# Attention and experts in one block, a fixed first unit, five narrow widths in halves, no transposes of empty blocks

## The diff under test

Most lines of the diff only move to another indentation, as the phases no longer open a block each; those are left out here, and so are the renamings of semaphores (arrays with one semaphore per head or per half become single ones that count on).

```diff
-NARROW = (96, 112)
-WIDTHS = NARROW + tuple(range(P, UNIT + 1, 8))
+NARROW = (96, 104, 112, 120, 128)
+WIDTHS = NARROW + tuple(range(P + 8, UNIT + 1, 8))
...
# phase_b, SyncE: weights of expert 0 while the last tile is under way
+            if tile.last:
+                sp.wait_ge(sc_mm, HEADS * TILES)
+                sp.wait_ge(qz_v, 2 * TILES)
+                sp.wait_ge(yb_p, TILES)
+                first_weights((0, 1))
+                sp.wait_ge(av_mm, HEADS * TILES)
+                first_weights((2, 3))
...
+            if tile.last:
+                biases()
+                sp.wait_ge(pr_mm, 2 * TILES)
+                first_weights((4, 5))
...
-            sp.wait_ge(tab_v, 1)
-            sp.wait_ge(m.idx_in, 16)
-            e = field_of(sp, m, 0, 0, E - 1)
-            for i in range(2):
-                expert_weights(sp, m, d, i, e).then_inc(m.c_w[i], 16)
...
# phase_b, GpSimd
+        nc.clear_and_free_semaphores(m.done_sems)
...
-            pool.wait_ge(tab_v, 1)
-            slots_of(nc, m, d, 0, 16)
-            gather(nc, m, d, 0)
+        pool.wait_ge(x3_out, 16 * TILES)
+        pool.dma_start(m.idx[:], d.slots[0:UNIT, :].rearrange("(b p) c -> p b c", p=P)).then_inc(m.idx_in, 16)
+        pool.wait_ge(m.idx_in, 16)
+        for b in range(UB):
+            rows_of(nc, m, d, b)
...
# phase_b, VectorE: the sort key of unit 0 becomes 0, it stays first
+        nc.vector.scalar_tensor_tensor(key, m.row[:], 1.0, key, ALU.is_ge, ALU.mult)
...
# phase_c, TensorE
-            def turn_x(q, u1, n=4):
-                for k in range(n):
-                    last = nc.tensor.transpose(trp[:, q % 2, k * P:(k + 1) * P],
-                                               xg[:, q // 2, ((q % 2) * 4 + k) * P:((q % 2) * 4 + k + 1) * P], m.ident[:])
+        def turn_x(q, u1, n=P):
+            for k in range(4):
+                last = nc.tensor.transpose(trp[:, q % 2, k * P:k * P + n],
+                                           xg[0:n, q // 2, ((q % 2) * 4 + k) * P:((q % 2) * 4 + k + 1) * P], m.ident[0:n, 0:n])
...
             def turn_last(u1):
+            last = pe.snap(last_width, min_val=0, max_val=len(WIDTHS) - 1)
                 pe.wait_ge(yT_a[KD - 1], u1)
-                for b in range(UB):
-                    pe.wait_ge(y_v[2 * b], u1)
-                    turn_y(2 * b + 1)
+            pe.wait_ge(y_v[0], u1)
+            turn_y(1)
+            pe.wait_ge(y_v[2], u1)
+            with pe.If(last < WIDTHS.index(P) + 1):
+                pe.sem_inc(y_tr[3], 1)
+            with pe.Else():
+                turn_y(3)
...
-                return ((0, P),) if n >= P else ((0, HALF), (HALF, HALF))
+            return ((0, P),) if n > P else ((0, HALF), (HALF, HALF))
...
-                if n <= P:
+            with pe.If(next_width < WIDTHS.index(P + HALF) + 1):
                     with pe.If(next_width < WIDTHS.index(P) + 1):
-                        turn_x(2, u1, 1)
-                        turn_x(3, u1, 1)
+                    pe.sem_inc(x_tr[2], 1)
+                    pe.sem_inc(x_tr[3], 1)
+                with pe.Else():
+                    turn_x(2, u1, HALF)
+                    turn_x(3, u1, HALF)
...
-                turn_y(2, 4 if n > P else 1)
+            if n > P:
+                turn_y(2)
+            else:
+                pe.sem_inc(y_tr[2], 1)
...
# the code of the first unit's width is entered once before the first rows are transposed
+        nc.switch_bb("first_rows", parent=entry)
+        first_rows()
+        pe.reg_mov(turned, 1)
+        pe.br("any_width")
+        nc.switch_bb("any_width", parent=entry)
+        go((), 0, "any")
             for c, n in enumerate(WIDTHS):
                 with nc.body(f"width{c}", parent=entry, valid_engines=[pe.engine]):
+                pe.br_lt(turned, 1, on_true="first_rows", on_false=f"unit{c}")
+                nc.switch_bb(f"unit{c}")
...
# build
-    for phase in (phase_a, phase_b, phase_c):
+    for phases in ((phase_a,), (phase_b, phase_c)):
...
-        nc.all_engine_barrier()
-        nc.clear_and_free_semaphores(sems)
-        nc.all_engine_barrier()
+        m.done_sems = sems
+    nc.clear_and_free_semaphores(m.done_sems)
```

More of the change, by code:

```diff
@@ new lines, in _ @@
+    @block.sync
+    def _(sp):
+        for b in range(2):
+            sp.dma_start(m.xin[b][:], d.mem[b * P:(b + 1) * P, :]).then_inc(mem_in[b], 16)
+        with nc.allow_non_contiguous_dma(reason="a gain to a partition"):
+            sp.dma_start(m.g_mem[:], d.norm_mem_g.rearrange("(k p) -> p k", p=P)).then_inc(g_mem_in, 16)
+        for half in range(2):
+            at = slice(half * D_X, (half + 1) * D_X)
+            sp.dma_start(m.w_xkv[:, :, at], d.w_xkv[:, at].rearrange("(k p) n -> p k n", p=P)).then_inc(wxkv_in[half], 16)
+        with nc.allow_non_contiguous_dma(reason="gains, one value to a partition"):
+            for tile, src in ((m.g_mix, d.norm_mix_g), (m.g_x, d.norm_xattn_g),
+                              (m.g_ffn, d.norm_ffn_g), (m.g_a, d.out_norm_a_g), (m.g_b, d.out_norm_b_g),
+                              (m.g_xq, d.xq_norm_g), (m.g_xk, d.xk_norm_g)):
+                sp.dma_start(tile[:], src.rearrange("(k p) -> p k", p=P)).then_inc(gains, 16)
+            for h in range(2):
+                at = slice(h * HEAD, (h + 1) * HEAD)
+                sp.dma_start(m.g_q[at, :], d.q_norm_g.rearrange("(p a) -> p a", a=1)).then_inc(gains, 16)
+                sp.dma_start(m.g_k[at, :], d.k_norm_g.rearrange("(p a) -> p a", a=1)).then_inc(gains, 16)
+            for j in range(CONV_W):
+                sp.dma_start(m.conv_w[:, j, :], d.conv_w[j].rearrange("(c p) -> p c", p=P)).then_inc(gains, 16)
+        for i, (a, b) in enumerate(IN_PARTS):
+            sp.dma_start(m.w_in[:, :, a:b], d.w_in[:, a:b].rearrange("(k p) n -> p k n", p=P)).then_inc(win_in[i], 16)
+            if i == 0:
+                sp.wait_ge(m_tr, MT)
+                sp.wait_ge(m_sq, MT)
+                for b in range(2):
+                    sp.dma_start(m.xin[b][:], rows(d.x, b)).then_inc(x_in[b], 16)
+        with sp.Fori(0, TILES // 2 - 1) as i:
+            for b in range(2):
+                seen = sp.snap(2 * i + (b + 1))
+                sp.wait_ge(x_tr, seen)
+                sp.dma_start(m.xin[b][:], rows(d.x, 2 * i + (b + 2))).then_inc(x_in[b], 16)
@@ new lines, in _, with mean, stage, scores @@
+    @block.vector
+    def _(dve):
+        def mean(ap, n):
+            return nc.vector.tensor_scalar(ap, ap, 1.0 / n, EPS, ALU.mult, ALU.add)
+        def stage(i, tile):
+            if not tile.first:
+                dve.wait_ge(sc_mm, nth(tile, 4 * i + 3) - HEADS)
+            for odd in range(2):
+                at = slice(odd * HEAD, (odd + 1) * HEAD)
+                last = nc.vector.tensor_copy(
+                    qz[at, 4 * i:4 * i + 4].rearrange("p (j two) t -> p j two t", two=2)[:, :, odd, :],
+                    m.qT[at, 2 * i:2 * i + 2, rows(tile)])
+            last.then_inc(qz_v, 1)
+        def scores(h, tile):
+            dve.wait_ge(sc_mm, nth(tile, h))
+            if isinstance(tile.t, int) and tile.t == 2 and h == 0:
+                dve.wait_ge(bias_in[1], 16)
+                nc.vector.memset(bias[CHUNK:P, :, 0:CHUNK], NEG)
+                dve.drain()
+            heads_upto(dve, at_mm, tile, h - 1)
+            dve.sem_inc(met_v, 1)
+            nc.vector.tensor_tensor_reduce(p[h % 2][:, 0:tile.bands * P], ps[:, 0:tile.bands * P],
+                                           bias[:, h, WINDOW - tile.bands * P:], 1.0, -3e38, ALU.add, ALU.max,
+                                           nm[:, h:h + 1])
+            dve.drain()
+            nc.vector.tensor_scalar(nm[:, h:h + 1], nm[:, h:h + 1], -1.0, None, ALU.mult).then_inc(sc_v, 1)
+        def values(h, tile):
+            dve.wait_ge(ex_a, nth(tile, h))
+            nc.vector.reciprocal(rs[:, h:h + 1], rs[:, h:h + 1])
+            dve.drain()
+            dve.wait_ge(av_mm, nth(tile, h))
+            if h == 0:
+                after(dve, ta_mm, tile)
+            nc.vector.tensor_scalar(o[:, h * HEAD:(h + 1) * HEAD], po[:, (h % 2) * HEAD:(h % 2 + 1) * HEAD],
+                                    rs[:, h:h + 1], None, ALU.mult).then_inc(o_v, 1)
+        def norm_a(i, tile):
+            dve.wait_ge(sqa_a, tile.n)
+            mean(ssa, D_ATT).then_inc(msa_v, 1)
+        def scale_a(i, tile):
+            dve.wait_ge(pwa_p, tile.n)
+            nc.vector.tensor_scalar(o[:], o[:], pw[:, 0:1], None, ALU.mult).then_inc(ya_v, 1)
+        def turn_a(i, tile):
+            dve.wait_ge(ta_mm, tile.n)
+            for k in range(CS):
+                last = nc.vector.tensor_scalar(yaT[:, k, :], ptp[:, k * P:(k + 1) * P], m.g_a[:, k:k + 1], None, ALU.mult)
+            last.then_inc(yaT_v, 1)
+        def project_a(c, tile):
+            dve.wait_ge(pr_mm, part(tile, c))
+            dve.wait_ge(x_in, tile.n * 16)
+            at = slice(c * 512, (c + 1) * 512)
```

(216 more changed lines are left out.)

1839 lines of the change are left out of this document (800 added, 1039 removed).

## The program it belongs to

```python
def _clamped_swiglu(gu):
    g = jnp.minimum(gu[..., ::2], SWIGLU_LIMIT)
    lin = jnp.clip(gu[..., 1::2], -SWIGLU_LIMIT, SWIGLU_LIMIT)
    return g * jax.nn.sigmoid(SWIGLU_ALPHA * g) * (lin + 1.0)
...
    logits = (hf @ w_router) + b_router
    top_val, top_idx = lax.top_k(logits, TOP_K)       # 4 of 32
    gates = jax.nn.softmax(top_val, axis=-1)
...
        xb = hf[tok]                                  # the rows of one expert, (n, 1024)
        act = _clamped_swiglu(xb @ w_gate_up[e] + b_gate_up[e])   # 1024 x 2048
        return act @ w_down[e] + b_down[e]                        # 1024 x 1024
...
    out = zeros.at[sorted_tok].add(sorted_gate[:, None] * y_sorted)
...
        x = x + y @ w_out[l]
        x = x + _memory_xattn(_rmsnorm(x, norm_xattn_g[l]), mem, ...)
        x = x + _moe(_rmsnorm(x, norm_ffn_g[l]), ...)
```

## Baseline

| | |
|---|---|
| time, median of 3 runs | 2553.64 us (2543.1 to 2558.45) |
| the profiled execution | 2542.42 us, span 2540.9 us |
| TensorE busy | 2390.6 us, 94% |
| VectorE, ScalarE, GpSimd busy | 37%, 23%, 11% |
| mean DMA rate over the span | 197 GB/s |
| gate and up matmuls, busy | 975.4 us |
| down matmuls, busy | 492.6 us |
| granted TensorE clock, mean | 0.977 |

### Profiler output for the unedited kernel

The page is one execution under the profiler, slowest core; times in us unless marked ns, Lnnn a source line. Parts: engine busy times, 40 slices in busy tenths (PEclk is TensorE's granted clock), DMA queues, the critical chain, the costliest instruction groups (busy, mean ns, idle before and its releaser), DMA issues.

```text
span 2540.9 us, 55393 instructions
## 1 busy us (share of the span) xinstructions
PE 2390.6 (94%) x22689; PEld 2079.6 (82%) x22690; DVE 929.7 (37%) x2550; ACT 590.2 (23%) x1425; POOL 268.3 (11%) x328
## 2 busy tenths in 40 slices
PE   7999996899999739999999999999999999999997
PEld 4768674455555429999999999999999999999997
DVE  1333232344444324445444434334333333332221
ACT  2111111234333212332222221221222111111111
POOL 0000001011111111111111111011011100000000
PEclk9999997999999869999999999999999999999998
DMA  8500004100100149999999988888877776666630
GB/s 310 63 13 17 0 1 173 62 34 34 43 34 34 57 144 371 370 374 367 342 341 328 315 293 292 282 291 287 276 269 258 266 265 232 225 228 224 216 122 16
DMA packets 239901, 499.84 MB, mean 197 GB/s; under 512 B 16768, under 2 KB 19352, under 8 KB 239792
## 3 DMA queue, kind: packets, MB, share of 16 engines
q1 hardware_dynamic: 223568, 452.90, 49.5%
q0 software_dynamic: 16224, 45.34, 8.8%
HBM read 460.58 MB, written 33.42 MB: 194 GB/s over the span
## 4 chain that ended last, share of the span: by engine, by line
PE 61%; issue 1%; DVE 0%; POOL 0%; DVEq 0%; POOLq 0%; ACT 0%; ACTq 0%
PE c_gu L1528 38%; PE c_gu L1548 19%; PE c_y L1502 2%; PE c_tr L1495 2%; POOL out L1435 0%; DVE c_gu L1654 0%; DVE xT L1659 0%; DVEq L1412 0%; DVE y L1667 0%; ACT yT L1647 0%; POOLq L111 0%; POOLq L104 0%; DVEq L1677 0%; ACTq L1647 0%; POOLq L1453 0%
## 5 line engine op out<-in xcount | busy, mean ns | idle before, releaser
L1528 PE MATMUL c_gu<-xT,w 128*64 128x96 f32 (+10 forms) x11264 | 975.4, 274 | 24.6 <-issue 24.6
L1528 PEld LDWEIGHTS c_gu<-xT,w 128*64 128x64 f32 (+1 forms) x11264 | 964.8, 165 | 30.8 <-issue 30.5
L1548 PE MATMUL c_gu<-aT,w 128*64 128x96 f32 (+10 forms) x5632 | 492.6, 273 | 0.3 <-issue 0.2
L1548 PEld LDWEIGHTS c_gu<-aT,w 128*64 128x64 f32 (+1 forms) x5632 | 477.0, 161 | 6.8 <-issue 4.6
L1642 ACT ACTIVATE sg<-g 128x256 f32<-128x256 f32 x256 | 106.7, 417 | 872.8 <-DVE g L1682 872.8
L1667 DVE TENSOR_SCALAR y<-c_y,cur 128x512 f32<-128x512 f32 x128 | 93.2, 749 | 530.8 <-PE c_y L1502 530.3
L1682 DVE TENSOR_SCALAR g<-c_gu,bg 128x256 f32<-128x256 f32 x256 | 123.8, 484 | 405.2 <-PE c_gu L1528 398.0
L1647 ACT ACTIVATE yT<-c_gu,bd 128x256 f32<-128x256 f32 x256 | 121.5, 474 | 332.2 <-PE c_gu L1548 332.2
L388 PE MATMUL a_cv<-hT,w_in_sb 128*128 128x128 f32 x1536 | 175.8, 277 | 1.3 <-DVE hT L547 1.3
L388 PEld LDWEIGHTS a_cv<-hT,w_in_sb 128*128 128x128 f32 x1536 | 174.5, 194 | 1.7 <-DVE hT L547 1.7
L126 POOL DMA_INDIRECT xg<-h_rows,idx x66 | 63.4, 961 | 841.0 <-PE c_tr L1495 816.1
(11 more groups left out here) (268 smaller groups left out, 1756.9 us busy)
## 6 DMA issues: line engine op xcount, KB each, us to landing
w<-in_w_gate_up SPq DMA_DIRECT2D x128, 2048.0 KB, 9.5
w<-in_w_down SPq DMA_DIRECT2D x64, 2048.0 KB, 9.0
xin<-in_x SPq DMA_DIRECT2D x16, 512.0 KB, 14.6
w_in_sb<-in_w_in SPq DMA_DIRECT2D x1, 6144.0 KB, 17.8
w_xkv_sb<-in_w_xkv SPq DMA_DIRECT2D x2, 2048.0 KB, 13.9
w_in_sb<-in_w_in SPq DMA_DIRECT2D x1, 4096.0 KB, 30.1
w_out_sb<-in_w_out SPq DMA_DIRECT2D x1, 4096.0 KB, 25.7
xin<-xin SPq DMA_DIRECT2D x8, 512.0 KB, 2.9
```

The costliest lines, as they stand in the source:

```text
L1528: last = nc.tensor.matmul(gup[at:at + m_, j % 4, half * UNIT:half * UNIT + n], w[i][:, k, c + 2 * at + half:c + 2 * (at + m_):2], xT[:, k, ...
L1548: last = nc.tensor.matmul(gup[at:at + m_, i % 4, 0:n], w[s_][:, k, c + at:c + at + m_], aT[:, k, 0:n], start=(k == 0), stop=(k == FS - 1))
```

## A guess before measuring

The prediction took TensorE to bound the expert stage, and the chain of table, gather and barrier the hand-over. It summed 12 + 3 + 27 + 18 - 5 = 55 us, from 2553.6 to 2498 us, range 2476 to 2518.

## Timing with the edit

New time over old: 0.9896, so faster.

The kernel after takes 2525.77 us (median of 4 runs, 2524.29 to 2527.4) against 2554.22 us before (4 runs, 2543.1 to 2558.45). The ratio is 0.9896, with a 95% interval of 0.9871 to 0.9922: faster by about 27 us, half of the 55 forecast. The time lies 8 us above the upper end of the forecast range, 2518 us.

What follows compares the result with a forecast made beforehand.

Steps and rivals of the forecast that it cites:

- the widths: Expert stage, narrow units: finer width classes multiplied in halves shorten gate and down matmuls, 27 us together.
- Hand-over: Between attention and experts: without barrier and table lookup, transposes some 6 us earlier and instruction wait mostly gone, 12 us.
- Fewer barriers and clears elsewhere: At the other ends of the phases: fewer clears and barriers save 3 us.
- Transposes: Expert units: dropped transposes save about 0.9 us in each of 17 narrow units, 0.3 in ten wide ones, 18 us.
- Costs: Expert stage: jump back among the widths and register sums of the counting semaphores lose 5 us.
- the jump back after the fixed first unit: Expert 0 first means TensorE jumps back among the widths afterwards, costing 4 us.
- the sums in registers: Register sums of the counting semaphores cost 1 us.
- The strongest way to the other side: New bodies in halves: code fetched beside weights stalls TensorE 6 us in most of seventeen narrow units; time about 2560 us.

## Looking back

### Why the prediction was right in direction and twice too large

**The main cause.** The kernel became about 27 us faster (ratio 0.9896) because empty transposes were left out, 14.7 us, and because the hand-over from attention to the experts, from the table of units to the first gate matmul, became 11.4 us shorter. The step that failed is the widths. The forecast held the five narrow widths in halves for its largest term, at 27 us, and the units of the traces show 7. With the old widths put back alone the kernel took 2532.3 us, 8 us more by the ratios (6.5 by the medians). The kernel before with the new widths alone took 2538.9 us, 11 us less than before by the medians and 14 by the ratio. Other costs of the change added 3.1 us in the stretch of the narrow units.

These terms give 14.7 + 11.4 + 6.8 - 3.1 = 29.8 us, where the forecast had 55: 20 us less from the widths, 3 less from the transposes, 3 less from barriers elsewhere and about 1 more from the two others together. The trace of after is 27.0 us shorter than that of an execution of the kernel before at 2553.1 us (spans of 2524.5 and 2551.5 us). The rest lies in two stretches: up to the table after was 2.6 us ahead, which is within what two executions of the unchanged kernel differ by there, and from the first unit at 144 to the end it was 5.4 us behind (744.9 us against 739.5). That last stretch took 737.6 to 744.9 us in the five traces of kernels with attention and experts in one block and 736.0 to 739.5 in the three traces without it. In the first 6 us of the unit at 232 the granted clock was 0.50 or 0.51 in three of the five, 0.72 in one and 1.00 in one, and 1.00 in all three without. That the change costs some us there is not excluded, and no run isolates it.

**Hand-over: forecast 12 us, measured 11.4.** From the writing of the table to the first gate matmul 26.9 us became 15.5. The forecast expected transposes 6 us earlier, without barrier and table lookup, and hardly any wait for instructions. Both show in the trace: transposes start 9.7 us after the table instead of 16.1, and the wait of 5.5 us for instructions ahead of the gate is gone. No run takes the barrier or the early entry into the first body out alone. What the forecast didn't see is how much of the gain hangs on when the first unit's weights are loaded. With them loaded only from 916 us on, the stretch took 24.4 us and the kernel 2536.2 us: beside the stream of 12 MB the read of indices held the gather up by 7.0 us instead of 1.7. That the early stream slows the end of attention doesn't show: the table came at 933.7 us with late weights and at 930.8 with early ones.

**Fewer barriers and clears elsewhere: forecast 3 us, measured none.** The first attention matmul is at 421.24 us after and at 421.09 us in the execution of before at 2553.1 us. From the last transposes to the end of the span it is 16.4 us, and was 15.95. The wait ahead of attention did fall from 9.76 to 8.70 us, but that phase starts where it did.

**Widths: forecast 27 us, measured 7 in the units.** Of the six units of up to 112 rows three fell to 104, as assumed, where a unit between others of its width takes 37.9 us instead of 40.4. That was to give 7 us and gave 4.6 (242.7 to 238.1 us), as the first entry into the new body (the copy of TensorE's code for one width) cost 2.3 us. The five of up to 128 rows were to give 20 us and gave 2.0 (232.3 to 230.3 us). Three things were mis-sized:
- How many fall to 120: two and a half were assumed, one did. By the forecast's own prices of 5.7 us for a unit that falls to 120 and 2.4 for one that stays at 128 that leaves 5.7 + 4 x 2.4 = 15.3 us, so 5 us of the miss are the count. (Its own rule, 30.5 - 26.5 = 4.0 us in the gate and half as much again in down, gives 6.0 rather than 5.7, which changes little.)
- What halves give at 128: 2.4 us were taken from the gate matmuls alone, where 0.18 us per column gave 28 us a unit, and 0.84 was measured. The gate matmuls took 115.3/4 = 28.8 us. With its waits counted the gate does gain 1.9 us over the whole body, but the body in halves gives 0.5 us back where TensorE changes between matmuls and transposes and 0.7 at the unit's end, where it waits 0.5 us for instructions and the whole body not at all. Four units times 2.4 - 0.84 are 6 us.
- What a body costs that runs once: the unit at 120 took 45.9 us, level with a whole unit at 128, since 3.6 us of instruction wait followed it. The next unit began at a granted clock of 0.68 and took 47.1 us instead of 45.4. So 5.7 - 0.3 us are missing at the unit itself and 1.7 at the next, 7 us together. With that class left out the kernel took 2518.0 us, and the five units 228.1 us instead of 230.3; in its trace most of the other gain lies at the units at 200 and 232, which took 3.0 us less each at a higher granted clock.

**Transposes: forecast 18 us, measured 14.7.** With the old ones put back the kernel took 2538.2 us, 12 us more by the medians and 17 by the ratios. A narrow unit got 1.0 us shorter without them (36.45 to 35.43 at width 96), where 0.9 was forecast: 13.1 us in the 17 narrow units. The fixed first unit gained another 1.2 us and the unit behind the last narrow one 0.5. The other wide units were forecast to gain 0.3 us each, and at width 144 they gained nothing: eight transposes of 64 rows took 0.71 us instead of 1.04, but the unit stayed at 50.6 us.

**Costs: forecast 5 us, measured 3.1.** The forecast priced the jump back after the fixed first unit at 4 us and the sums in registers at 1. The jump back waited 2.35 us. With the same widths and transposes, the units at 96 and 136 together took 370.4 us with the fixed first unit and 368.5 with the sorted list. But some 1.8 of these 1.9 us are the longer ends of the six units at 96 (0.3 each), so the fixed first unit itself cost next to nothing. The register part was the larger one: narrow units end with a wait of 0.8 us at width 96, before 0.5, and with the old transposes put back they were still 0.25 to 0.3 us longer than before, which makes 4 to 5 us in all. The first unit at 128 was 1.0 us shorter (48.1 us against 49.0 in the kernel before with the new widths), and over the whole stretch 3.1 us remain. That the longer ends are the added register moves and branches was only argued; no run takes them out alone.

**The strongest way to the other side**, that halves would stall TensorE for code by 6 us in most narrow units, did not come. The waits for instructions are real but smaller. They sit where a body is entered, repeated or left: 3.6 us after the body of 120, which ran once, 1.2 to 1.35 us at the other entries into bodies in halves, and 0.5 to 0.85 us at each repetition. By the Trainium skill, "Runtime: NRT & Kernel Launch", section on instruction fetch mechanics, code is fetched ahead sequentially and a taken branch out of the fetched pages stalls until its target has come. The trace agrees for jumps over a class (3.3 to 4.2 us ahead of widths 168, 200 and 232). Why leaving the body of 120 for its neighbour costs as much, when the others cost 1.3 us, stays open. That it ran only once is not enough: the body of 168 ran once too, and the matmuls at 176 follow it without any wait, as those at 184 follow 176.

```profile
2158.75 1.46 PE L1550 MATMUL c_gu<-xT,w 128*128 128x176 f32 x8
```

### What to carry to other kernels

Price a finer size class by whole units of the trace, not by its matmuls: count how many items fall into it, add the wait at each repetition and at the entry, and try leaving out a class that only one item uses. Do not start a large stream of weights right ahead of small reads that the next stage waits for. Loading the weights earlier took the first gate matmul from 24.4 to 15.5 us after the table; loading them after the reads was not tried in the changed kernel. Leaving out work on padding in the bounding engine paid in full in the narrow units, 1.0 us each, but shorter transposes at width 144 paid nothing, so the gain is to be read from the unit's length.

### What was not expected of the hardware

After a wait of about the same length the granted clock can differ, in TensorE code that is the same. Windows from the first gate matmul of the unit at width 200 on, in the first profiled execution of the kernel before, after a wait of 3.64 us (window, us, PE busy us (instructions), granted clock, DMA share, GB/s):

```profile
2372.86:2378.86 6.00, 6.00 (x37) 1.00 0.80 281
```

The second execution of the same kernel, after a wait of 3.94 us, in a window that opens 0.9 us ahead of the unit's first matmul:

```profile
2380.00:2387.00 7.00, 6.08 (x26) 0.76 0.70 261
```

The changed kernel, after a wait of 3.62 us:

```profile
2350.13:2356.13 6.00, 6.00 (x19) 0.53 0.81 282
```

The clock stood at 2.4 GHz in the first and at 1.2 GHz nearly throughout in the last, and the 32 matmuls took 5.7 and 8.4 us. The unit as a whole took 71.4 to 74.8 us in the eight traces. Together with the slower rise of the clock early in attention (158 matmuls against 184 in 40 us) this explains most of how one profile of the kernel before came out some 10 us shorter than the other. A difference of a few us between two single traces is worth nothing until the clock of both is looked at.
